# A fused transformer layer on one core: late merge tiles, delta-rule tail and adaLN tiles in a new order

**Trace summary.** The page is one execution under the profiler, slowest core; times in us unless marked ns, Lnnn a source line. Parts: engine busy times, 40 slices in busy tenths (PEclk is TensorE's granted clock), DMA queues, the critical chain, the costliest instruction groups (busy, mean ns, idle before and its releaser), DMA issues.

```text
span 3052.1 us, 43214 instructions
## 1 busy us (share of the span) xinstructions
PE 2851.0 (93%) x16836; PEld 2424.8 (79%) x16836; DVE 1735.1 (57%) x2826; ACT 998.2 (33%) x1306; POOL 18.7 (1%) x21
## 2 busy tenths in 40 slices
PE   6999997887886898998999999999999999999998
PEld 3687776666783897997988888888878888888887
DVE  1365665434325433645299777776755666666665
ACT  1001014322111432333211455554433444444443
POOL 0000000000000000000000000000010000000000
PEclk9999999998876999999999999999999999999999
DMA  9877665563203677543434556566986887878884
GB/s 402 333 268 255 218 242 156 176 206 152 90 35 137 248 287 319 197 172 133 183 126 174 195 213 241 213 227 267 385 308 237 290 289 289 289 287 290 289 289 166
DMA packets 192823, 707.42 MB, mean 232 GB/s; under 512 B 21942, under 2 KB 137270, under 8 KB 156086
## 3 DMA queue, kind: packets, MB, share of 16 engines
q1 hardware_dynamic: 181030, 671.96, 59.2%
q10 hardware_dynamic: 9360, 16.85, 1.4%
q0 software_dynamic: 2304, 16.78, 1.4%
HBM read 662.82 MB, written 51.09 MB: 234 GB/s over the span
## 4 chain that ended last, share of the span: by engine, by line
PE 81%; DVE 9%; DMA 4%; SPq 4%; issue 2%; ACT 1%; DVEq 0%
PE psum L1121 13%; PE psum L1171 8%; PE psum L1172 8%; PE psum L1170 8%; PE psum L1122 6%; PE psum L1080 5%; PE psum L574 5%; PE psum L967 5%; PE psum L968 4%; PE psum L969 4%; DMA ring<-in_w_ada 2%; DVE xT L1696 2%; PE psum L1101 2%; DVE CK L1697 2%; PE psum L553 2%
## 5 line engine op out<-in xcount | busy, mean ns | idle before, releaser
L2199 DVE TENSOR_TENSOR w_lo<-ring,w_hi 128x1024 fp32r<-128x1024 f32 x464 | 545.1, 1220 | 196.0 <-ACT w_hi L1562 196.0
L1121 PE MATMUL psum<-h_both,w_hi 128*128 128x512 f32 x1664 | 594.4, 399 | 1.2 <-DVE h_both L2215 1.2
L1122 PE MATMUL psum<-h_both,w_lo 128*128 128x256 f32 x1664 | 466.5, 280 | 0.0
L1562 ACT ACTIVATE w_hi<-ring 128x1024 fp32r<-128x1024 f32 x464 | 451.8, 1045 | 32.2 <-ACT CK L1549 32.1
L1170 PE MATMUL psum<-w_hi,acts 128*128 128x512 f32 x1024 | 398.4, 389 | 0.0
L1172 PE MATMUL psum<-w_hi,acts 128*128 128x512 f32 x1024 | 398.4, 389 | 0.0
L1171 PE MATMUL psum<-w_lo,acts 128*128 128x512 f32 x1024 | 398.3, 389 | 0.0
L574 PE MATMUL psum<-hT,ring 128*128 128x264 f32 x1600 | 371.7, 394 | 6.9 <-DVE xT L1966 6.9
L1121 PEld LDWEIGHTS psum<-h_both,w_hi 128*128 128x128 f32 x1664 | 313.5, 188 | 79.6 <-issue 7.9
L574 PEld LDWEIGHTS psum<-hT,ring 128*128 128x128 f32 x1600 | 307.6, 194 | 66.3 <-DVE xT L1966 7.1
L1122 PEld LDWEIGHTS psum<-h_both,w_lo 128*128 128x128 f32 x1664 | 313.8, 189 | 0.0
(11 more groups left out here) (435 smaller groups left out, 3889.1 us busy)
## 6 DMA issues: line engine op xcount, KB each, us to landing
ring<-in_w_peer_u SPq DMA_DIRECT2D x64, 2048.0 KB, 8.2
ring<-in_w_peer_v SPq DMA_DIRECT2D x64, 2048.0 KB, 7.6
ring<-in_w_ada SPq DMA_DIRECT2D x48, 2048.0 KB, 12.3
ring<-in_w_in SPq DMA_DIRECT2D x42, 2048.0 KB, 8.4
arena<-gelu_scratch SPq DMA_DIRECT2D x64, 512.0 KB, 8.4
arena<-route_w SPq DMA_DIRECT2D x64, 512.0 KB, 9.3
ring<-in_cache_cmp SPq DMA_DIRECT2D x64, 256.0 KB, 3.7
ring<-in_cache_slc SPq DMA_DIRECT2D x128, 128.0 KB, 2.2
```

The lines of the kernel that those rows point to most:

```text
L1121: pe.matmul(out, top[:, k, c], h2_both[:, :, k, 0:SEQ], start=k == 0, stop=False)
L1122: mm = pe.matmul(out[:, SEQ:2 * SEQ], rest[:, k, c], h2_hi[:, k, 0:SEQ], start=False, stop=k == KT - 1)
L1562: act.activation(w_hi[:, s % 2, cols], ring[:, s, cols], ACT.Copy).then_inc(S["expert_hi"], 1)
L2199: dve.tensor_tensor(w_lo[:, s, cols], ring[:, s, cols], w_hi[:, s % 2, cols], ALU.subtract).then_inc(S["expert_lo"], 1)
```

**Timings so far.**

- median of 3 runs: 3070.23 us (3059.12 to 3070.76)
- the profiled execution's own time, and its span: 3053.88 us, 3052.1 us
- granted TensorE clock, mean: 0.963
- busy, PE / DVE / ACT: 2851.0 us (93%) / 1735.1 (57%) / 998.2 (33%)
- chain that ended last: PE 81%, DVE 9%, DMA 4%, SPq 4%
- DMA: 707.42 MB, mean 232 GB/s

**Reference program.**

```python
ada = c @ w_ada + b_ada                      # 48 tiles of 256 columns: sh1 sc1 gt1 sh2 sc2 gt2
proj = (rmsnorm(x) * (1 + sc1) + sh1) @ w_in # 42 tiles; the last 16 are "merge"
o_dn, S_new = gated_delta(q, k, v, g, beta, S0)   # prompt in chunks; samples take one step from S0
o_dn = rmsnorm(o_dn, dn_norm_w) * silu(z)
g_nsa, g_dn = split(sigmoid(merge))
mixed = g_nsa * (o_nsa @ w_br_a) + g_dn * (o_dn @ w_br_b)
x = x + gt1 * (mixed @ w_out)
h2 = rmsnorm(x) * (1 + sc2) + sh2
x = x + gt2 * peer(h2)                       # top-k over key scores, 16384 experts
```

**Patch.** Seven things are moved. (1) The samples' state product and the merge projection beside it are interleaved, matmul by matmul; VectorE scales the state by its decay earlier, inside the level loop of the delta rule. (2) The prompt's norm sums and roots are taken in between, with all heads in one product. (3) The late merge tiles run by quarters of their input half (both output halves of a quarter, then the next), with splits in six rotating quarters. (4) The outer products stand between the quarters of merge tiles 0 to 2. (5) Only two adaLN tiles stay behind the merges; eight go between the out-projection's tiles and eight between the early fp32 score tiles. (6) The out-projection rotates over three pairs of PSUM banks, and banks 6 and 7 serve the adaLN tiles. (7) The loads follow in the new order. The sums are the same but for the order and the place of the decay factor.

```diff
--- before.py
+++ after.py
@@ -62,10 +62,15 @@
 N_ADA0 = 2 * D // 256
 N_ADA1 = 30
-LAST_ADA = [(2, 26), (3, 26), (0, 27), (1, 27), (2, 27), (3, 27)]
+PAGED_LATE = (6, 6, 4, 8)
+N_ADA_OUT, N_ADA_GATE = 32, 40
+MERGE_PLACES = [(3, 20), (2, 21), (3, 21), (2, 22), (3, 22), (0, 23), (1, 23), (2, 23), (3, 23), (0, 24), (1, 24)]
+LAST_ADA = [(2, 24), (3, 24)]
+BR_USE, OUT_USE, PQ_USE, EARLY_USE = 25, 27, 31, 33
...
 N_MERGE_LATE = N_MERGE // 2 - N_MERGE_EARLY - 1
+MERGE_QUARTERS = 6
 MERGE_B = [24, 26, 28, 30, 32, 34, 44, 46]
...
@@ -74,7 +79,9 @@
 N_U = 64
 N_V = 64
 N_FP = 12
-U_USE, V_USE = 34, 50
+U_USE, V_USE = 35, 51
+EARLY = "ffafaffafafafafafaff"
+EARLY = [(c, EARLY[:p].count(c), p % 4, EARLY_USE + p // 4) for p, c in enumerate(EARLY)]
 STEP_TOKENS = 4
...
+            return MERGE_PLACES[m]
+        def merge_paged(m):
+            return (PAGED if m < 5 else PAGED_LATE)[MERGE_PLACES[m][0]]
+        def dense_place(q):
+            if q < 8:
+                return q % 4, BR_USE + q // 4
+            if q < 16:
+                return 2 * q % 4, OUT_USE + 2 * (q - 8) // 4
+            return q % 4, PQ_USE + (q - 16) // 4
+        def ada_out_place(n):
+            return (2 * n + 1) % 4, OUT_USE + (2 * n + 1) // 4
+        def merge_top_part(m, c):
...
@@ -400,55 +438,57 @@
             for m in range(2):
                 load(m, 20, I["s_delta0"][m])
             load(2, 20, I["w_in"][T_END // 2 + N_MERGE_EARLY])
-            load(3, 20, I["w_ada"][N_ADA1])
+            def load_merge(m):
+                s, use = merge_place(m)
+                load(s, use, I["w_in"][T_END // 2 + N_MERGE_EARLY + 1 + m])
+            load_merge(0)
             sp.wait_ge(S["delta_ready"], 5)
             sp.dma_start(O["p_delta"], Yb).then_inc(S["s2_stored"], 16)
+            load_merge(1)
+            load_merge(2)
             for m in range(2):
                 sp.wait_ge(S["smp_new"], m + 1)
                 sp.dma_start(O["s_delta"][m], ring[:, m, :]).then_inc(S["smp_stored"], 16)
+                load_merge(3 + m)
             sp.wait_ge(S["s2_stored"], 16)
             sp.wait_ge(S["smp_stored"], 32)
             for m in range(2):
-                sp.sem_inc(slot_used[m], 1)
+                sp.sem_inc(slot_used[m], 3)
...
+            for m in range(5, N_MERGE_LATE):
+                load_merge(m)
...
-            load(3, 30, I["w_out"][3])
-            for s in range(SLOTS):
-                load(s, 31, I["w_out"][4 + s])
+                    load(s, i + BR_USE, tile_of("w_br", 4 * i + s))
+            for n in range(8):
+                load(*dense_place(8 + n), I["w_out"][n])
+                if n == 1:
+                    sp.wait_ge(slot_used[3], BR_USE + 3)
+                    sp.dma_start(xT[:], I["x"]).then_inc(S["x_again"], 16)
+                load(*ada_out_place(n), I["w_ada"][N_ADA_OUT + n])
...
             with sp.Fori(0, 2) as i:
                 for s in range(SLOTS):
-                    load(s, i + 32, tile_of("w_peer_q", 4 * i + s))
-            for s in range(2):
-                load(s, U_USE, I["w_peer_u"][s])
+                    load(s, i + PQ_USE, tile_of("w_peer_q", 4 * i + s))
+            def load_early(kind, n, s, use):
+                load(s, use, I["w_peer_u"][n] if kind == "f" else I["w_ada"][N_ADA_GATE + n])
+            for place in EARLY[:2]:
+                load_early(*place)
             sp.wait_ge(S["pq_evac"], 8)
             sp.dma_start(keys, I["w_keys"]).then_inc(S["keys_in"], 16)
-            for s in (2, 3):
-                load(s, U_USE, I["w_peer_u"][s])
-            with sp.Fori(0, 3) as i:
-                for s in range(SLOTS):
-                    load(s, i + U_USE + 1, tile_of("w_peer_u", 4 * i + s + 4))
+            for place in EARLY[2:]:
+                load_early(*place)
+            for s in range(SLOTS):
+                load(s, U_USE + 3, I["w_peer_u"][N_FP + s])
             with sp.Fori(0, N_BLOCK) as i:
...
@@ -932,74 +972,111 @@
                 mm = pe.matmul(quarter(6, h), Mb[:, 2 * h + 1, :], VN[:, h, :], start=True, stop=True)
...
+            def spread_sums():
+                pe.wait_ge(S["hn_sq"], 5)
+                pe.wait_ge(S["smp_kq"], 2)
+                for h in range(H):
+                    pe.matmul(bank[1][0:H, 0:SEQ], cst("onecol")[:, 13 - h:13 - h + H], o_square[:, h, :], start=(h == 0), stop=(h == H - 1))
+                pe.matmul(bank[1][:, SEQ:SEQ + 64], ones[:], smp["prod"], start=True, stop=True).then_inc(S["hn_sum"], 1)
+            def spread_roots():
+                pe.wait_ge(S["hn_done"], 5)
+                pe.wait_ge(S["delta_ready"], 5)
+                for h in range(H):
+                    mm = pe.matmul(bank[4 + h // 2][:, h % 2 * SEQ:h % 2 * SEQ + SEQ], ident[0:H, h:h + 1].broadcast_to((H, P)), o_row,
+                                   start=True, stop=True)
+                mm.then_inc(S["hn_sum"], 1)
             pe.wait_ge(S["smp_kq"], 1)
-            for m in range(64):
-                if m % 32 == 0:
-                    pe.wait_ge(slot_full[m // 32], 16 * (21 - PAGED[m // 32]))
-                mm = pe.matmul(bank[0][:, 2 * m:2 * m + 2], ring[:, m // 32, m % 32 * P:(m % 32 + 1) * P], kq[:, m, :],
-                               start=True, stop=True)
-            mm.then_inc(S["smp_mm"], 1)
-            pe.wait_ge(S["smp_kq"], 2)
-            pe.matmul(bank[1][:, 0:64], ones[:], smp["prod"], start=True, stop=True).then_inc(S["smp_mm"], 1)
-            pe.wait_ge(S["smp_vn"], 1)
             pe.wait_ge(S["o_evac"], 2)
-            pe.wait_ge(S["smp_evac"], 2)
-            pe.transpose(bank[1][0:64, 0:P], smp["kc"], ident)
-            pe.transpose(bank[1][0:64, P:2 * P], smp["vn"], ident).then_inc(S["smp_mm"], 1)
-            project(2, 20, T_END + 8, 2, PAGED[2])
-            pe.wait_ge(S["delta_ready"], 5)
-            for n in range(8):
+            pe.wait_ge(slot_full[2], 16 * (21 - PAGED[2]))
+            pe.wait_ge(S["proj_evac"], T_END + 2 * N_MERGE_EARLY + 2)
+            for n in range(2 * KT):
+                if n == 4:
+                    spread_sums()
+                if n == 18:
+                    spread_roots()
+                if n % KT == 0:
+                    pe.wait_ge(S["smp_rows"], n // KT * 2 + 3)
+                for m in (2 * n, 2 * n + 1):
+                    mm = pe.matmul(bank[0][:, 2 * m:2 * m + 2], ring[:, m // 32, m % 32 * P:(m % 32 + 1) * P], kq[:, m, :],
+                                   start=True, stop=True)
+                if n == 2 * KT - 1:
+                    mm.then_inc(S["smp_mm"], 1)
+                j, k = n // KT, n % KT
+                mm = pe.matmul(bank[2 + j][:, 0:NT], slot_kt(2)[:, k, j * P:(j + 1) * P], hT[:, k, :], start=(k == 0), stop=(k == KT - 1))
+                if k == KT - 1:
+                    mm.then_inc(slot_used[2] if j else S["proj_mm"], 1)
+            def three_pass(out, w, w_top, x, x_top, start, stop):
+                pe.matmul(out, w_top, x_top, start=start, stop=False)
+                pe.matmul(out, w, x_top, start=False, stop=False)
+                return pe.matmul(out, w_top, x, start=False, stop=stop)
+            def sample_turn():
+                pe.wait_ge(S["smp_vn"], 1)
+                pe.transpose(bank[4][0:64, 0:P], smp["kc"], ident)
+                pe.transpose(bank[4][0:64, P:2 * P], smp["vn"], ident).then_inc(S["smp_mm"], 1)
+            def sample_sums():
+                pe.wait_ge(S["hn_sq"], 6)
+                pe.matmul(bank[7][:, 0:64], ones[:], smp_square, start=True, stop=True).then_inc(S["hn_sum"], 1)
+            def sample_outer(n):
                 pe.wait_ge(S["smp_diag"], n + 1)
                 b = 4 + n % 2 * 2
                 for m in range(2):
                     mm = pe.matmul(bank[b + m], ktok, vdiag[:, 4 * m:4 * m + 4, :].rearrange("p m n -> p (m n)"), start=True, stop=True)
-                mm.then_inc(S["smp_outer"], 1)
-            for n in (9, 10):
-                if n == 9:
-                    pe.wait_ge(S["smp_new"], 2)
-                head_sum(n, 4)
-            pe.wait_ge(S["hn_std"], 6)
-            def three_pass(out, w, w_top, x, x_top, start, stop):
-                pe.matmul(out, w_top, x_top, start=start, stop=False)
-                pe.matmul(out, w, x_top, start=False, stop=False)
-                return pe.matmul(out, w_top, x, start=False, stop=stop)
+                mm.then_inc(S["smp_mm"], 1)
+            def beside_merge(m, c):
+                place = 4 * m + c
+                if place == 0:
+                    sample_turn()
+                if place == 1:
+                    sample_sums()
+                if 2 <= place < 10:
+                    sample_outer(place - 2)
             def late_merge(m):
-                s, b = m % 2 * 2, m % 2 * 2
-                for j in range(2):
-                    pe.wait_ge(S["proj_evac"], T_END + 2 * (m + N_MERGE_EARLY + 1) + j + 1)
-                    for k in range(KT):
-                        if j == 0 and k % 4 == 0:
```

(233 more changed lines are left out.)

158 lines of the change are left out of this document (50 added, 108 removed).

**After the run.** The edit saved 1.4% of the run time.

The changed kernel takes 3023.66 us (median of 4 runs, 3015.66 to 3026.08) against 3066.2 us before (median of 4, 3059.12 to 3070.76): a ratio of 0.9859, 95% interval 0.9829 to 0.9889. It is faster, by 42.5 us. The forecast was 3010 us with a range of 2990 to 3030 us, 60 us saved where 42.5 came. The 3010 us count from the 3070.23 us of three runs; a fourth put the median before at 3066.2 us, so the time is 13.7 us off and the saving 17.5 us.

The account below looks back on a forecast made before the run. A chain, not work, bounds the 303.5 us from state product to branch projection; the change cuts it to 204 us, 99 less. Minus 35 for returning adaLN tiles and 4 for the norm, 60 us saved: 3010 us, range 2990 to 3030.

Parts of the forecast that it names:

- The moved adaLN tiles: Merge stage: sixteen adaLN tiles leave it and come back later at 2.2 us each, 35 us, with TensorE full there too.
- Transfers held: Loads beside merges and out-projection: should keep up, two tiles in 14 us, 292 GB/s with TensorE full.
- The slower outcome that the forecast named: Merge, out-projection and fp32 tiles: about 3 us waiting at each of 31, 93 us, time about 3103 us; slower given 0.04.
- The step that failed: Interleaved state product and projection: at most 44 us, taken as 36 because wide matmuls should keep the clock up.
- sums and roots: The norm's sums and roots in the changed stretch: some 7 us, as an estimate.
- the handover behind the out-projection: Norm behind the out-projection: a few microseconds more, entered as 4 us in the sum.

**Why the forecast of a faster kernel was right, and why it gained less.**

**The main cause of the gain is the delta rule's tail, and it is worth the whole of it.** The kernel got 42.5 us faster (3066.2 to 3023.66 us). With the norm, the outer products and the first merge tile's splits alone put one behind the other again, and the adaLN tiles left in their new places, it took 3076.69 us, 1.0029 of the kernel before. In the trace the tail fell from 115.5 to 53.9 us, and 15.3 us of outer products moved between the quarters of the merge tiles, where they run at 1.91 us a pair: 46.3 us net. Before, TensorE was busy for only 79.6 of the 115.5 us, because each pair of outer products waited for VectorE and the norm and the first splits came last with almost no TensorE work beside them. The mean clock there was 0.60, and not for the gaps alone: in the state product's 27.35 us it was 0.50 with TensorE busy throughout.

**The moved adaLN tiles cancel out.** The forecast took sixteen tiles of 2.2 us out of the merge stage and had them come back later, because TensorE is full there, and so they did. Without the outer products the merge stage fell by 44.7 us (29.4 + 15.3); the out-projection, the fp32 tiles and the rest grew by 24.9 + 19.5 + 2.0 = 46.4 us. With eight of the tiles put back in the merge stage that stage grew by 27.2 us, the out-projection shrank by 26.3 us, and the kernel took 3030.08 us, not to be told from 3023.66 by the intervals. The eight tiles between the fp32 score tiles were not put back; for them there are only the lengths of the stages.

**Transfers held, as forecast.** An adaLN tile and an out-projection tile take 14.06 us beside two loads, and neighbouring stages moved 255 and 233 GB/s with TensorE at 129 of 146 and 201 of 208 us. The slower outcome that the forecast named, about 3 us of waiting at each of 31 tiles, didn't come.

**The step that failed is the clock where the state product and one merge projection are interleaved.** That is 10.8 us of the miss. The forecast took 36 us for the state product with its projection, "because the wide matmuls should keep the clock up", and 7 us for sums and roots. The part took 53.8 us. The sums and roots took 4.55 and 5.52 us and the thirty-two steps (two state matmuls and one of the projection each) 43.7 us, as much as the two took one behind the other before (27.35 + 16.63 = 44.0 us). Interleaving alone won nothing, and with the sums and roots left out of it, it lost: 54.7 us at 0.51 for the two. In the changed kernel, from the roots to the end, 24.5 us, TensorE was busy throughout and the granted clock 0.50, and a step took 1.74 us where it took 0.89 us at 1.00. Three runs say why. With the roots moved to the end, every step behind the sums took 0.89 us, and the clock fell only behind the roots, under the first merge tile. With the state matmuls 64 columns wide the clock fell at the roots all the same, but came back after 5.5 us. With the roots in place but over 128 rows instead of 8 it did not fall, they took 3.45 us, and the part took 41.2 us, with the kernel at 3002.29 us. So in this kernel the clock fell at or just behind the roots in all five profiled executions that had them over 8 rows inside or right behind the interleave, with the clock at 1.00 before them, and not in the one that had them over 128. The two-column interleave kept a clock that was up and didn't bring one back. That is 12.6 us of the stage.

The Trainium skill's page "TensorE: Matmul & The Clock Gate", in "Why this matters for your kernels", advises to keep TensorE free of idle gaps so that the clock doesn't fall. This trace doesn't bear that out as enough: the clock fell, and stayed down, with 24.5 of 24.5 us busy. The same table says that a single matmul over 32 rows takes as long as one over all 128, and here the same holds down to 8 rows: sixteen root instructions took 3.66 us over 8 rows and 3.45 us over 128, both at a granted clock of 1.00.

**The second miss is the handover behind the out-projection**, priced at "a few microseconds". Beside 17.6 us for eight tiles it cost 7.3 us (24.9 - 17.6), 3.3 more than the 4 us that the forecast's sum held for it. ScalarE split the next projection's tile before it added the last adaLN bias, on which the norm's sums wait. The chain of the changed kernel there, L1597 the split, L1322 the bias, L1126 the sums:

```profile
1323.00 3.88 ACT wd_hi L1597 x4
1326.88 0.32 ACT adaT L1322 x2
1327.25 10.19 PE psum L1126 x32
```

The sums took 7.40 us before. With the bias ahead of the split (a single run, 3007.61 us) the stretch took 141.6 instead of 146.2 us: 2.0 us less waiting, and the sums 7.7 us at a clock of 1.00 instead of 10.19 at 0.72. Why the rest came out dearer is open: the fp32 tiles and what follows cost another 3.9 us over the 17.6 forecast (19.5 + 2.0 - 17.6). The merge stage came 2.2 us under its forecast (158.6 us against 130 for eleven merge tiles, 15.4 for the outer products, 4.4 for two adaLN tiles and 11 for turns, last splits and handovers). Together 10.8 + 3.3 + 3.9 - 2.2 = 15.8 us, by the stages' lengths, of the 17.5 us between the saving forecast and the one measured; the rest lies within the scatter of the runs.

**What to carry to other kernels.**

Count a stage's chain of small dependent steps, with the clock that it runs at, before counting its work: outer products of 1.9 us a pair took 4.5 to 5.1 us a pair, on average, where they stood alone. Moving work that TensorE must do anyway from one full stage to another gained nothing here. When small matmuls are woven into wide ones, look at the granted clock in short windows: eight over 8 rows cost 12.6 us here, and padding them with zero weights to 128 rows took that back.

**What the runs showed of the hardware that was not expected.**

- The granted clock fell in a stretch where TensorE was never idle. In four profiled executions with the roots over 8 rows in the middle of the interleave, those sixteen instructions took 5.52, 4.99, 4.20 and 5.65 us; over 128 rows they took 3.45 us. With the roots over 8 rows at the end of the part they took 3.66 us, and the clock fell right behind them. Whether the few rows matter by themselves elsewhere was not tried.
- Whether the clock came back went with the stream: with the sums left out of the interleave all 54.7 us stayed near 0.51; behind the sums over 128 rows the steps ran at 1.00; with the state matmuls 64 columns wide it came back in 5.5 us, and under a merge tile's matmuls within 3.5 us.
- Widening those matmuls from 2 to 64 columns cost little: at the full clock four instructions took 0.39 us instead of 0.34, and the two of the projection behind them 0.50 instead of 0.55, so a step stayed at 0.89 us.
- Code that the edits leave alone differed by up to 18 us from one execution to the next at the start of the tail (885.6 to 903.9 us), along with a granted clock of 0.92 to 0.97 between 300 and 600 us.
